# Constant matrix products put into TensorE's program at eight places of a two-block transformer kernel

## The chip, the cores and the metric

The kernel runs on one core of a Trainium2 chip. TensorE multiplies matrices, VectorE (DVE), ScalarE (ACT) and GpSimd (POOL) do the rest, SyncE (SP) issues most DMAs; each engine has its own program and they meet at semaphores. The metric is the device time of one execution in microseconds (us), lower is better. The profile comes from one execution.

## The reference

`first_block` runs two layers on a sequence of 256 tokens of width 1024: each is a norm, a mixer, a norm, a residual sum, and the same around a convolutional FFN. The mixer of layer 0 is dilated attention in 3 groups of 8 heads; that of layer 1 is the RG-LRU, a gated linear recurrence. `second_block` takes the result (the latent tokens) with 256 context tokens through an adaptive norm (shift, scale and gate come from a condition), a mixer of gated delta rule and retention, and a SwiGLU FFN:

```python
for layer in range(DEPTH):                      # first block
    h = rms_norm(x, norm_mix_pre[layer])
    h = dilated_attention_mixer(h, ...) if layer % 2 == 0 else rglru_mixer(h, ...)
    x = x + rms_norm(h, norm_mix_post[layer])
    h = conv_ffn(rms_norm(x, norm_ffn_pre[layer]), ...)
    x = x + rms_norm(h, norm_ffn_post[layer])
...
sh1, sc1, g1, sh2, sc2, g2 = adaln(c, ada_w[layer], ada_b[layer])     # second block
h_lat = modulate(rms_norm_2(x, norm_mix_g[layer]), sh1, sc1)
h_ctx = modulate(rms_norm_2(x_ctx, norm_mix_g[layer]), csh1, csc1)
y = hybrid_mixer(h_ctx, h_lat, ...)             # gated delta rule and retention, both directions
x = x + g1 * (y[:, CTX_LEN:] @ w_out[layer])
x = x + g2 * swiglu(modulate(rms_norm_2(x, norm_ffn_g[layer]), sh2, sc2), ...)
return rms_norm_2(x, final_g)
```

All of it is fp32.

## The kernel before

Each engine's program is one hand-written function that issues its work in a fixed order; waits on semaphores tie the programs together. All weights stream from HBM in 2 MB chunks through a ring, issued by SP in the order of use. The large products are made of three products of rounded parts: ScalarE rounds a weight tile to a high part (line 311), VectorE subtracts for the low part (line 315; line 346 does so for a residual's or mixer's activations, lines 266 and 271 for a norm's), and TensorE multiplies high by high, high by low and low by high. A "unit" is the set of products on one weight tile (128 x 1024); three buffers of parts run round, and ScalarE and VectorE take weight parts and evictions in the order in which their programs name them. So a unit starts when its parts, made ahead, and its activations are there. Lines 407 and 411 are the up projection of the FFN, 490 and 518 the input projections of the second and third mixer, 579 the output and down projections. Small products and attention are plain fp32 products through the helper `mm` (line 197).

TensorE's program for the first mixer follows a list, `attention_order()` (line 66). Its end reads

```python
s(6), a(0), t(6), a(1), ("H", 0, 0), s(7), o(6), w(0), w(1), t(7), w(2), o(7)]
```

where `s` is a head's scores, `t` the transposes of its probabilities (nine 128x128 blocks, line 2074), `o` the head's output, `w` a unit of the output projection `p_mix0`, and `a` a chunk of the condition's vectors (shift, scale, gate, line 2014). The probabilities of a head are made by ScalarE (exp) and VectorE (lines 1465 to 1467); the transposed blocks are copied out of PSUM by ScalarE (line 1073), as is the head's output (line 1076).

After each mixer and FFN there is a residual sum with a norm: VectorE adds and scales the residual (lines 637 and 645), GpSimd makes the reciprocal of the root (line 290), VectorE scales the rows (line 227), TensorE turns them (line 246), ScalarE and VectorE take the turned banks out as parts (lines 256, 266, 264, 271). `beside_norm(first, end, residual, norm)` is TensorE's part of that, five times: it places one or two chunks of the condition's vectors (`ada`) and their turns (`ada_turn`) into the waits, and the transposes of both row tiles (`norm.tensor`). The first-block norms `n_ffn0`, `n_mix1` and `n_ffn1` have no shift; `n_lat` and `n_ffn2` in the second block have one.

The RG-LRU (`lru_gate`, products with 256 columns) makes its gates between the units of `lin1`; then VectorE scans (lines 1575 to 1582) and the output projection `p_mix1` begins. In the second block, TensorE turns keys and queries of retention (`turn`, line 2158) and goes over to the steps of the recurrence: each of the first three starts with the products of the state, `heads(4 * d + 3, ...)` for the two directions, whose results GpSimd adds to the states (line 960). Before it, TensorE waits until ScalarE has evicted the last turned tile (`trans_done`, line 1234) and VectorE its token tiles.

Of the kernel before, what the change touches and what calls it, by code (L numbers as in the profile page):

```python
# [13 lines left out]
P = 128  # L14
# [93 lines left out]
def build_program(nc, A, out):  # L108
    ctx = ExitStack()
    with ctx:  # L110
# [1886 lines left out]

        @block.tensor
        def _(pe):
            pe.wait_ge(S_("rel_in"), 32)  # L2000
            for g in range(GROUPS):
                last = mm(ps[0:HEADS, g, 0:WLEN], relb[0:BUCKETS, HEADS * g:HEADS * (g + 1)], onehot[0:BUCKETS, g, :], True, True)
# [28 lines left out]
            for kind, a, g in ORDER:  # L2031
                if kind in "VK":
                    unit = UNIT[(kind, a, g)]
                    if unit >= 2:
                        pe.wait_ge(S_("proj_out"), unit - 1)
                    qkv0.tensor(pe, CHUNK[(kind, a, g)], (unit % 3, (unit + 1) % 3), n_mix0)
                elif kind == "A":
                    if a == 0:
                        pe.wait_ge(S_("proj_out"), 2 * len(proj))
                        pe.wait_ge(S_("sel_in"), 16)  # L2040
                    ada(a)
                    if a:
                        ada_turn(a - 1)
                elif kind == "W":
                    if a == 0:
                        pe.wait_ge(S_("ada_out"), ADA_EARLY)
                        pe.wait_ge(S_("logits"), HEADS)
                    p_mix0.unit(pe, a)
                elif kind == "H":
                    ada_turn(ADA_EARLY - 1)  # L2050
                elif kind == "S":

                    pe.wait_ge(S_("proj_out"), UNIT[("K", a // 2, 2)] + 2)
                    if a:
                        pe.wait_ge(S_("logits"), a)
                    q = QKb[(a // 2) % 2]
                    for gg in range(GROUPS):
                        mm(ps[:, 3 + gg, 0:256], q[:, gg, a % 2, P:2 * P], q[:, gg, 2 + a % 2, :], True, True)
                        last = mm(ps[:, 3 + gg, 256:384], q[:, gg, a % 2, 0:P], q[:, gg, 2 + a % 2, 0:P], True, True)
                    last.then_inc(S_("scores"), 1)  # L2060
                elif kind == "T":

                    pe.wait_ge(S_("probs"), a + 1)
                    blocks = [(gg, c) for gg in range(GROUPS) for c in (256, 0)] + [(gg, 128) for gg in range(GROUPS)]
                    for i, (gg, c) in enumerate(blocks):
                        n = i // 4

                        if i == 0 and a:
                            pe.wait_ge(S_("pT_out"), 3 * a)
                        if i == 4 and a:  # L2070
                            pe.wait_ge(S_("oT"), a)
                        if i == 8:
                            pe.wait_ge(S_("pT_out"), 3 * a + 1)
                        last = nc.tensor.transpose(ps[:, 6 + n % 2, (i % 4) * P:(i % 4 + 1) * P], L[a % 2][:, gg, c:c + P], ident)
                        if i % 4 == 3 or i == 8:
                            last.then_inc(S_("pT"), 1)
                else:
                    pe.wait_ge(S_("pT_out"), 3 * a + 3)
                    pe.wait_ge(S_("proj_out"), UNIT[("V", a // 4, 2)] + 2)
                    h4 = a % 4  # L2080
                    for gg in range(GROUPS):
                        mm(ps[:, 7, 0:P], V[:, 0, gg, h4, :], PT[:, 2 * gg, :], gg == 0, gg == GROUPS - 1)
                    for gg in range(GROUPS):
                        mm(ps[:, 7, P:S], V[:, 0, gg, h4, :], PT[:, 2 * gg + 1, :], gg == 0, False)
                    for gg in range(GROUPS):
                        last = mm(ps[:, 7, P:S], V[:, 1, gg, h4, :], PT[:, 6 + gg, :], False, gg == GROUPS - 1)
                    last.then_inc(S_("head_out"), 1)

            def beside_norm(first, end, residual, norm):

                pe.wait_ge(S_("out_gained"), TT * residual.index + 1)
                ada(first)
                pe.wait_ge(S_("out_gained"), TT * residual.index + 2)
                for i in range(first + 1, end):
                    ada(i)
                    ada_turn(i - 1)
                if end - first == 1:
                    ada_turn(first)
                norm.tensor(pe, [0])
                if end - first > 1:  # L2100
                    ada_turn(end - 1)
                norm.tensor(pe, [1])
                pe.wait_ge(S_("ada_out"), end)

            p_mix0.tensor(pe, 3)
# [25 lines left out]
            lru_gate(3, lgw)  # L2131
            pe.wait_ge(S_("lru_xc"), 4)
            lin1.tensor(pe, 3)
            p_mix1.tensor(pe)
            beside_norm(5, 7, r_mix1, n_ffn1)
            up_ffn1.tensor(pe, n_ffn1)
# [146 lines left out]
            for t in LATENT:  # L2283
                turn("rqT", t)
            trans_done(pe, "rqT", 3)
            pe.wait_ge(S_("tok_vector"), TT2 + 3 * TT)
            for step in range(STEPS):
                if step >= 2:
# [251 lines left out]
```

## Time and profile before

| | us |
|---|---|
| median of 3 runs | 1410.08 |
| lowest and highest run | 1407.02, 1410.38 |
| the profiled execution | 1408.05 |
| its span on the chip | 1406.1 |
| TensorE busy in it | 1321.2 |
| VectorE, ScalarE, GpSimd busy | 917.6, 683.7, 65.4 |

The span is the time from the first to the last instruction; 1.95 us lie around it. The profile gives the mean granted clock of TensorE as 0.982 of 2.4 GHz: nearly everywhere it is full, in some short stretches half. A record in the trace is one piece of work on an engine, and an instruction of the program can be more than one record. Ends of matmuls are modelled, so the durations of successive matmuls overlap: what a product costs in a row of products is the distance between starts.

### The profile page before, as it was taken

The numbers are of one execution on the slowest core, as the hardware profiler recorded it, in microseconds if no ns is written. First come the engines' busy times: TensorE is split into PE (matmuls) and PEld (weight loads), VectorE is DVE, ScalarE is ACT, GpSimd is POOL, SyncE is SP. The second block draws the span as 40 slices with busy tenths as digits, with TensorE's granted clock in tenths as the row PEclk, the third lists the DMA queues.
The fourth block names the chain that finished last, engine by engine and source line by source line (L and its number), as shares of the span: only waits on it lengthen the run. The fifth ranks groups of instructions, "written<-read, shape, count | busy, mean of one in ns | idle before, by whom it ended". The sixth has DMA issues, their size and how long they took to land.

```text
span 1406.1 us, 19176 instructions
## 1 busy us (share of the span) xinstructions
PE 1321.2 (94%) x7808; PEld 1136.3 (81%) x7808; DVE 917.6 (65%) x1409; ACT 683.7 (49%) x1060; POOL 65.4 (5%) x105
## 2 busy tenths in 40 slices
PE   7999999898999999989999999999988989999997
PEld 5899988777788887977888886777778987688885
DVE  4444543346888856676888877655987655666665
ACT  4444444344666655665666754253421114454553
POOL 1000000001000001000000000022022100000000
PEclk9999999999999999999999999999999999999999
DMA  9644334536555557437555545223440003655551
GB/s 362 249 153 163 120 120 142 211 134 243 183 181 180 179 187 276 151 120 285 179 192 199 199 175 215 93 88 120 145 130 1 2 1 120 240 180 180 186 202 61
DMA packets 31525, 230.16 MB, mean 164 GB/s; under 512 B 11168, under 2 KB 14624, under 8 KB 18512
## 3 DMA queue, kind: packets, MB, share of 16 engines
q1 hardware_dynamic: 25712, 218.27, 43.3%
q10 hardware_dynamic: 4720, 7.02, 1.4%
q0 software_dynamic: 1008, 3.67, 0.7%
q8 instruction: 61, 1.00, 0.3%
q14 instruction: 24, 0.20, 0.0%
HBM read 225.50 MB, written 3.44 MB: 163 GB/s over the span
## 4 chain that ended last, share of the span: by engine, by line
PE 80%; DVE 12%; ACT 5%; issue 2%; DMA 0%; POOL 0%; ACTq 0%; POOLq 0%; DVEq 0%
PE ps L407 17%; PE ps L579 14%; PE ps L197 11%; PE ps L458 10%; PE ps L411 9%; PE ps L546 5%; PE ps L449 5%; PE ps L518 4%; DVE parts L315 3%; PE ps L490 2%; ACT parts L311 1%; DVE arena L1479 1%; PE ps L2014 1%; ACT arena L1087 1%; DVE arena L1815 1%
## 5 line engine op out<-in xcount | busy, mean ns | idle before, releaser
L315 DVE TENSOR_TENSOR parts<-ring,parts 128x1024 fp32r<-128x1024 f32 x354 | 432.5, 1226 | 286.5 <-ACT parts L311 216.5
L311 ACT ACTIVATE parts<-ring 128x1024 fp32r<-128x1024 f32 x354 | 373.5, 1057 | 308.1 <-PE ps L411 105.5
L407 PE MATMUL ps<-hall,parts 128*128 128x512 f32 x1120 | 398.1, 399 | 8.9 <-DVE parts L315 3.9
L411 PE MATMUL ps<-hall,parts 128*128 128x256 f32 x1120 | 316.5, 283 | 0.0
L579 PE MATMUL ps<-parts 128*128 128x512 f32 x1128 | 263.9, 393 | 12.2 <-DVE parts L346 10.0
L407 PEld LDWEIGHTS ps<-hall,parts 128*128 128x128 f32 x1120 | 212.7, 190 | 60.9 <-issue 8.0
L579 PEld LDWEIGHTS ps<-parts 128*128 128x128 f32 x1128 | 211.1, 189 | 62.5 <-DVE parts L346 15.8
L411 PEld LDWEIGHTS ps<-hall,parts 128*128 128x128 f32 x1120 | 214.6, 192 | 0.0
L197 PE MATMUL ps<-arena 128*128 128x128 f32 (+2 forms) x1238 | 166.4, 294 | 22.9 <-DMA arena<-in_rel_bias 7.1
L197 PEld LDWEIGHTS ps<-arena 128*128 128x128 f32 (+1 forms) x1238 | 154.8, 196 | 32.2 <-issue 13.1
L458 PE MATMUL ps<-hall,parts 128*128 128x256 f32 x1152 | 140.4, 284 | 0.7 <-ACT arena L1051 0.7
L458 PEld LDWEIGHTS ps<-hall,parts 128*128 128x128 f32 x1152 | 138.7, 192 | 1.1 <-ACT arena L1051 1.1
L1479 DVE SCALAR_TENSOR_TENSOR arena<-arena,par 128x255 f32<-128x255 f32 (+1 forms) x192 | 80.0, 480 | 18.7 <-ACT arena L1087 17.9
L546 PE MATMUL ps<-parts,hall 128*128 128x512 f32 x336 | 83.0, 403 | 2.1 <-DVE parts L315 2.1
L546 PEld LDWEIGHTS ps<-parts,hall 128*128 128x128 f32 x336 | 63.5, 191 | 18.1 <-DVE parts L315 3.0
L449 PE MATMUL ps<-parts,hall 128*128 128x512 f32 x288 | 69.9, 403 | 4.5 <-DVE hall L266 2.5
L449 PEld LDWEIGHTS ps<-parts,hall 128*128 128x128 f32 x288 | 55.7, 195 | 18.0 <-ACT arena L1051 3.3
L518 PE MATMUL ps<-hall,parts 128*128 128x512 f32 (+1 forms) x288 | 59.5, 368 | 5.2 <-issue 2.8
L518 PEld LDWEIGHTS ps<-hall,parts 128*128 128x128 f32 x288 | 49.5, 197 | 14.1 <-issue 5.8
L287 POOL TENSOR_SCALAR smallp<-small 128x1 f32<-128x1 f32 x24 | 5.5, 228 | 1038.7 <-ACT arena L624 649.7
L1087 ACT ACTIVATE arena<-arena,par 128x256 f32<-128x256 f32 x96 | 49.6, 587 | 3.9 <-DVE arena L390 3.9
L490 PE MATMUL ps<-hall,parts 128*128 128x256 f32 x384 | 47.4, 285 | 1.5 <-DVE hall L266 1.3
(213 smaller groups left out, 1045.4 us busy)
## 6 DMA issues: line engine op xcount, KB each, us to landing
ring<-in_W SPq DMA_DIRECT2D x100, 2048.0 KB, 8.0
arena<-distance_tables SPq DMA_DIRECT2D x8, 384.0 KB, 7.6
gains<-in_gains POOLq DMA_DIRECT2D x5, 512.0 KB, 7.5
ring<-in_W SPq DMA_DIRECT2D x4, 512.0 KB, 8.9
arena<-in_gate_w ACTq DMA_DIRECT2D x1, 2048.0 KB, 10.2
matrices<-arena ACTq DMA_DIRECT2D x8, 256.0 KB, 2.8
x<-in_x SPq DMA_DIRECT2D x1, 1024.0 KB, 5.7
gates<-in_ada_gate_b POOLq DMA_DIRECT2D x2, 512.0 KB, 6.4
```

The costliest lines, as they stand in the source:

```text
L197: return nc.tensor.matmul(o, l, r, start=start, stop=stop)
L311: return nc.scalar.activation(unit_weights(n, 0, weights), weights, ACT.Copy)
L315: return nc.vector.tensor_tensor(unit_weights(n, 1, weights), weights, unit_weights(n, 0, weights), ALU.subtract)
L407: last = nc.tensor.matmul(ps[:, b, :].rearrange("p (a b) -> p a b", a=2), w[:, 0, :], hparts[:, :, k, :], start=k == 0, stop=False)
L411: last = nc.tensor.matmul(ps[:, b, 0:S], w[:, 1, :], hparts[:, 0, k, :], start=False, stop=k == KT - 1)
L449: last = nc.tensor.matmul(ps[:, banks[t], :], hparts[:, x_part, k, t * P:(t + 1) * P], parts[:, u % NPARTS, w_part, w0:w0 + 512], start=k ...
L458: last = nc.tensor.matmul(ps[:, banks[n // 2], (n % 2) * S:(n % 2 + 1) * S], parts[:, u % NPARTS, w_part, k * P:(k + 1) * P], hparts[:, x_ ...
L490: last = nc.tensor.matmul(ps[:, 4 + 2 * (i % 2) + n // 2, (n % 2) * S:(n % 2 + 1) * S], parts[:, u % NPARTS, w_part, k * P:(k + 1) * P], h ...
L518: last = nc.tensor.matmul(o, parts[:, u % NPARTS, w_part, k * P:(k + 1) * P], h, start=k == 0 and x_part == 1, stop=k == KT - 1 and w_part ...
L546: last = nc.tensor.matmul(ps[:, b, :], hall[:, t // TT, x_part, k, t % TT * P:(t % TT + 1) * P], parts[:, u % NPARTS, w_part, w0:w0 + 512] ...
L579: last = nc.tensor.matmul(ps[:, 2 * t + half, :], parts[:, n % NPARTS, x_part, D + t * P:D + (t + 1) * P], parts[:, n % NPARTS, w_part, w0 ...
L1479: last = v.scalar_tensor_tensor(dst, src, pcol("ffn_conv_w", (layer * 3 + tap) * 48 + ft), dst, ALU.mult, ALU.add)
```

## The change

A helper `constant_products(bank, times)` issues `times` products of the 128x128 identity with two constant 128x128 tiles (256 columns) into a PSUM bank. Nothing reads them, and each overwrites the one before. It is called at eight places, all in TensorE's program; nothing else is changed:

- ahead of the transposes of the last head (`t(7)`): 17
- in `beside_norm`: 3 behind the first chunk of vectors; 3 more where there is only one chunk (`n_ffn0`); 4 behind the transposes of the first row tile; behind those of the second 5, or 10 where the norm has a shift
- ahead of the second mixing output `p_mix1`: 16, behind an added wait for the ScalarE work that reads the bank
- ahead of retention's steps: 22, into the bank of the last turned tile

By the norms that is 15 + 12 + 12 + 17 + 17 = 73, and 128 in all.

```diff
+            def constant_products(bank, times):
+                for _ in range(times):
+                    mm(ps[:, bank, 0:2 * P], ident, cst[:, 0:2, :].rearrange("p a b -> p (a b)"), True, True)
...
                 elif kind == "T":
+                    if a == HEADS - 1:
+                        pe.wait_ge(S_("pT_out"), 3 * a)
+                        constant_products(6, 17)
                     pe.wait_ge(S_("probs"), a + 1)
...
                 pe.wait_ge(S_("out_gained"), TT * residual.index + 1)
                 ada(first)
+                constant_products((first + 1) % 2, 3)
                 pe.wait_ge(S_("out_gained"), TT * residual.index + 2)
                 for i in range(first + 1, end):
                     ada(i)
                     ada_turn(i - 1)
                 if end - first == 1:
                     ada_turn(first)
+                    constant_products(3, 3)
                 norm.tensor(pe, [0])
+                constant_products(3, 4)
                 if end - first > 1:
                     ada_turn(end - 1)
                 norm.tensor(pe, [1])
+                constant_products(3, 10 if norm.shift else 5)
                 pe.wait_ge(S_("ada_out"), end)
...
             lin1.tensor(pe, 3)
+            pe.wait_ge(S_("lru_tanh"), 6)
+            constant_products(0, 16)
             p_mix1.tensor(pe)
...
             trans_done(pe, "rqT", 3)
+            constant_products(turned_bank(TRANS.index(("rqT", 3))), 22)
             pe.wait_ge(S_("tok_vector"), TT2 + 3 * TT)
```

TensorE's queue from the last head's transposes to the first FFN: line, output, input, shape, and how often in a row (line numbers behind the change are higher by up to 15; 2074 and 2082 are the same transposes, 2014 and 2019 the same vectors).

```order
 L579 MATMUL ps<-parts 128x512 x24
-L2074 MATMUL ps<-cst,arena 128x128 x9
+L197 MATMUL ps<-cst 128x256 x17
+L2082 MATMUL ps<-cst,arena 128x128 x9
 L579 MATMUL ps<-parts 128x512 x12
 L197 MATMUL ps<-arena 128x128 x9
 L579 MATMUL ps<-parts 128x512 x60
-L2014 MATMUL ps<-ring,condT 32x512 x8
+L2019 MATMUL ps<-ring,condT 32x512 x8
+L197 MATMUL ps<-cst 128x256 x3
```

Units 0 and 1 of the output projection (x24) stand ahead, unit 2 (x12) and the head's output (x9) behind; the 17 products stand between units and transposes.

TensorE's queue at the norm of the second block, from the down projection of the second FFN to the projection of the third mixer (the two rows out of `sel,row` are the turns of the vectors):

```order
 L579 MATMUL ps<-parts 128x512 x144
-L2014 MATMUL ps<-ring,condT 32x512 x16
+L2019 MATMUL ps<-ring,condT 32x512 x8
+L197 MATMUL ps<-cst 128x256 x3
+L2019 MATMUL ps<-ring,condT 32x512 x8
 L197 MATMUL ps<-sel,row 128x2 x4
 L246 MATMUL ps<-cst,arena 128x128 x8
+L197 MATMUL ps<-cst 128x256 x4
 L197 MATMUL ps<-sel,row 128x2 x4
 L246 MATMUL ps<-cst,arena 128x128 x8
+L197 MATMUL ps<-cst 128x256 x10
 L518 MATMUL ps<-hall,parts 128x512 x96
```

The three products stand between the two chunks of vectors, the four and the ten behind the two sets of transposes; the order of what was there is the same.

TensorE's queue at the second mixer, between the last gate and the output projection:

```order
 L197 MATMUL ps<-arena 128x256 x16
 L490 MATMUL ps<-hall,parts 128x256 x96
+L197 MATMUL ps<-cst 128x256 x16
 L579 MATMUL ps<-parts 128x512 x96
-L2014 MATMUL ps<-ring,condT 32x512 x16
+L2019 MATMUL ps<-ring,condT 32x512 x8
```

The first row is two gates' 16 products, of the same shape as the added ones; the 16 constant products stand ahead of the output projection's first unit.

## Rows read from the trace of the kernel before

**Rows 1.** The page: busy time of the engines, and the chain by engine.

```profile
PE 1321.2 (94%) x7808; PEld 1136.3 (81%) x7808; DVE 917.6 (65%) x1409; ACT 683.7 (49%) x1060; POOL 65.4 (5%) x105
...
PE 80%; DVE 12%; ACT 5%; issue 2%; DMA 0%; POOL 0%; ACTq 0%; POOLq 0%; DVEq 0%
```

**Rows 2.** Line 197, gate products (min/median/max ns); the chain: start us, us, what.

```profile
L197 PE MATMUL ps<-arena x32: 377/379/381, 572.2 to 578.9; 128*128 128x256 f32 x32
...
590.82 6.91 PE ps L197 x32
```

**Rows 3.** Timeline, TensorE, ScalarE: start us, us, operation, [idle before it <-releaser].

```profile
278.90 1.46 PE L2074 MATMUL ps<-cst,arena 128*128 128x128 f32 x7 [4.14 <-DVE arena L1467]
...
298.33 1.03 PE L2074 MATMUL ps<-cst,arena 128*128 128x128 f32 x8
...
305.10 1.05 ACT L311 ACTIVATE parts<-ring 128x1024 fp32r<-128x1024 f32 x1
```

**Rows 4.** Timeline of TensorE at the norm behind the first mixer.

```profile
322.69 1.02 PE L197 MATMUL ps<-sel,row 128*128 128x2 f32 x8 [0.92 <-DVE arena L637]
324.44 1.09 PE L246 MATMUL ps<-cst,arena 128*128 128x128 f32 x8 [0.73 <-DVE arena L227]
326.66 1.65 PE L246 MATMUL ps<-cst,arena 128*128 128x128 f32 x8 [1.12 <-DVE arena L227]
329.03 0.77 PE L407 MATMUL ps<-hall,parts 128*128 128x512 f32 x1 [0.72 <-DVE hall L266]
...
329.81 0.63 PE L407 MATMUL ps<-hall,parts 128*128 128x512 f32 x1
...
330.45 0.63 PE L407 MATMUL ps<-hall,parts 128*128 128x512 f32 x1
```

**Rows 5.** Timeline of TensorE at the norms behind the first FFN and the second mixer.

```profile
541.71 1.92 PE L2014 MATMUL ps<-ring,condT 128*32 128x512 f32 x16 [0.61 <-DVE arena L637]
...
548.60 3.24 PE L490 MATMUL ps<-hall,parts 128*128 128x256 f32 x24 [1.31 <-DVE hall L266]
...
652.17 0.40 PE L407 MATMUL ps<-hall,parts 128*128 128x512 f32 x1
...
652.52 0.39 PE L407 MATMUL ps<-hall,parts 128*128 128x512 f32 x1
```

**Rows 6.** Timeline of ScalarE and TensorE ahead of the second mixing output.

```profile
595.40 0.48 ACT L1136 ACTIVATE arena<-ps,small 128x256 f32<-128x256 f32 x1
...
613.16 7.34 PE L579 MATMUL ps<-parts 128*128 128x512 f32 x24 [3.93 <-DVE parts L346]
621.37 3.94 PE L579 MATMUL ps<-parts 128*128 128x512 f32 x16 [0.88 <-DVE parts L346]
```

**Rows 7.** Timeline of TensorE at the second block's norm and the SwiGLU's.

```profile
862.27 5.04 PE L518 MATMUL ps<-hall,parts 128*128 128x512 f32 x14 [2.38 <-DVE hall L271]
...
1210.26 0.47 PE L407 MATMUL ps<-hall,parts 128*128 128x512 f32 x1 [2.38 <-DVE hall L271]
```

**Rows 8.** The chain of waits around retention's start.

```profile
1019.50 1.79 PE ps L197 x16
...
1036.26 3.65 issue
1039.91 3.77 PE ps L197 x16
```

**Rows 9.** Windows: length, busy us of each engine, granted clock, DMA share, GB/s.

```profile
327.00:334.00 7.00, 6.28 (x23) 5.19 (x22) 5.17 (x11) 3.03 (x8) 0.00 (x0) 0.51 0.49 183
613.80:617.20 3.40, 3.40 (x10) 2.62 (x9) 3.37 (x6) 2.39 (x4) 0.00 (x0) 0.50 0.00 0
...
1037.00:1043.80 6.80, 3.89 (x18) 3.92 (x19) 4.86 (x10) 0.00 (x0) 1.09 (x2) 0.50 0.44 104
1211.10:1217.90 6.80, 6.19 (x18) 4.53 (x18) 6.18 (x10) 1.93 (x2) 0.00 (x0) 0.50 0.45 193
200.70:204.10 3.40, 3.39 (x11) 2.94 (x12) 0.73 (x1) 0.73 (x2) 0.00 (x0) 0.51 0.28 120
```

## The prediction

> **What bounds the kernel now.** I read the page first: TensorE is busy 94% of the span, and the chain that ended last runs through it for 80% [rows 1]. So time added to TensorE's queue costs its full length wherever no wait covers it. What a wait covers is a question of single places, so the next views were the chain of waits and the timeline of TensorE around each of the eight places where products are added. In a timeline row the bracket is the idle time ahead of it and who ended it. Last I read the granted clock there: some stretches run at 1.2 GHz (0.50 or 0.51) behind a wait [rows 9], and filling those waits could save that time.
>
> **The price of one product.** It multiplies a 128x128 fp32 constant with 256 fp32 columns, through line 197. The trace has that shape in the gates of the second mixer: each record takes 377 to 381 ns from its start to its modelled end, and 32 records in a row take 6.91 us, 0.216 us apiece [rows 2]. But a record is not a product: the program issues 16 there (the gate's loops are 2 x 2 x 2, two gates in a row), so **a product is two records, 0.432 us**. A transpose against the identity is a single record (eight instructions, eight records [rows 4]), but the new products are no transposes. The 128 products are 55.3 us of TensorE at full clock. I take 0.432; the low bound, one record, is the first rival.
>
> The Trainium skill, page "FP8 and Floating Point Precision", section "TensorE Precision Notes", says true fp32 takes four passes through the array. Four passes of 256 columns, a column a cycle at 2.4 GHz, would be an estimate of 0.43 us a product by that page; the trace agrees with its two records of 0.216 [rows 2], and nothing in the sum needs it.
>
> **Place by place**, each a shift of the work behind it, in the order of the program.
>
> *Last head's transposes, 17 products, 7.34 us.* The wait ahead of transposes that the trace shows belongs to head 6: 4.14 us idle until DVE's probabilities [rows 3], and the change leaves that alone. Ahead of head 7 the output products and two units stand in the queue, and the transposes start at 298.33 with no idle bracket at all [rows 3]. The probabilities were ready before. The new wait ahead of the products is the one that the first transpose makes anyway. Nothing covers the products: **+7.34**. Behind them ACT copies the transposed blocks and next the output, and only then splits the next weights (at 305.10 [rows 3]), in order on its queue; so unit 4, which waits for those parts, shifts as well and returns nothing.
>
> *Norm behind the first mixer, 3 + 3 + 4 + 5.* TensorE idles 0.92, 0.73, 1.12 and 0.72 us there [rows 4]. Products of 1.30, 1.30, 1.73 and 2.16 us go in. Step by step, each set behind the later of its wait and the products, the second transposes come 1.0 late, and the five products behind them end at 330.7, where the FFN's first product started at 329.03. In exchange the half clock (0.51 from 327 to 334 [rows 9]) goes: the eight pairs of a unit are 0.64 apart there and 0.35 at full clock (the pitches of rows 4 and rows 5), 2.3 us back: **-0.6**.
>
> *Norm behind the first FFN, 3 + 4 + 5.* The wait is 0.61 [rows 5]; the next matmul could follow some 0.16 before a record's modelled end (379 ns less the 216 between records [rows 2]), so 1.30 us of products shift by 0.51. Between the two rows' transposes there is no idle, and 1.73 adds in full: the second transposes are 2.2 late. The evictions that the first unit waits for take 1.31 us of idle [rows 5], less than the five products' 2.16; unit 1 waits for DVE's split, which shifts with the transposes. No clock fell here in this execution, so nothing comes back: **+2.4**.
>
> *Ahead of the second mixing output, 16.* The added wait, for the third gate group's bank, was met at 595.9 [rows 6] and costs nothing. Idle 3.93 until DVE's parts at 613.16 [rows 6], products 6.91: the first unit starts 2.9 late, at full clock rather than 0.50 [rows 9], and ends some 1.2 late. The third unit waits for DVE until 621.37 anyway [rows 6] (a chain of scans that does not wait for TensorE), so nearly all of both effects vanishes there: **+0.15**.
>
> *Norm behind the second mixer, 3 + 4 + 5.* Same pattern as behind the first FFN, with the same 0.61 of wait and no fall of the clock: **+2.05**.
>
> *Norm of the second block, 3 + 4 + 10.* Again 0.61 and then no idle; the second transposes are 2.3 late. The wait behind them, 2.38 [rows 7], becomes 4.32 of products; but the norm's banks come one after the other at DVE's pace, shifted by 2.3, so the unit ends about 2.3 late, even at full clock (before, 14 records took 5.04 us there [rows 7], which is mostly the slow clock): **+2.3**.
>
> *Retention, 22, 9.50 us.* ACT's last eviction ends at 1036.26 and TensorE's first state products start at 1039.91 [rows 8]. The products end at 1045.76, 5.85 late. The half clock went over these state products: 16 records take 3.77, and 1.79 at full clock [rows 8], about 2 us back. What follows is GpSimd's update of the state and the second step; the first direction's update starts after half of those products, and by that what is left, 5.85 less 2, comes to about 4: **+4.2** with the gaps between the engines.
>
> *Norm ahead of the SwiGLU, 3 + 4 + 10.* The two vector products run on without a wait (the transposes follow one another without idle), so 1.30 + 1.73 shift the second transposes by 2.8 after a small gap. The wait of 2.38 [rows 7] is covered. Three pairs of the next unit ran at 1.2 GHz and gain 0.3 each: **+1.8**.
>
> The sum is 7.34 - 0.6 + 2.4 + 0.15 + 2.05 + 2.3 + 4.2 + 1.8 = **+19.6 us**. TensorE's work runs on behind each place, so I let it all reach the end: 1408.05 + 19.6 = 1427.7. The profiled execution lies 2 us below the median of 1410.08, inside the spread of the three runs, and I predict **1428**.
>
> **Rivals.** *A product costs one record, 0.216.* The trace has one record for one instruction, but only for transposes [rows 4]. All eight places shrink: +3.7 at the last head, -2.2 at the first norm, +0.9 and +0.7 at the next two, +0.2 at the third, 0 ahead of the mixing output and ahead of the SwiGLU, -0.5 at retention: +2.8, **1411**, within 0.3%. 5%.
>
> *Faster: the products are covered and only the clock is left.* Then the stretches of rows 9 run at 2.4 GHz: 2.3 at the first norm, 1 at the second block's norm, 2 at retention, 1.3 ahead of the SwiGLU, none at the mixing output: -6.6, **1401.5**. It would need a wait of 7 us ahead of the last head and of 9.5 at retention; the rows show none and 3.65. 3%.
>
> The Trainium skill, "TensorE: Matmul & The Clock Gate", section "Why this matters for your kernels", asks for TensorE to be kept busy and free of idle gaps between bursts, which speaks for this change; the rows agree that the clock falls behind the waits, but they also bound what it can return to 6.6 us, against 55 us of added work.
>
> *Part of the delay is taken up behind.* As at the mixing output, a later stretch that is bound by DVE or ACT may swallow a shift: at retention (+4.2, with DVE's own work behind it) and at the norms of the first FFN and the second mixer. If half of these 11 us goes and the last head's stays, the time is about **1421**. 17%. Still slower.
>
> *The clock falls elsewhere.* The stretches at half clock that no product touches (200.7, 279.2 and others) may lie otherwise in another execution, and a shift of 20 us moves what follows: a row such as 200.70 to 204.10 [rows 9] costs 1.7 us, so two either way give +-3.4 about the forecast; it belongs to its range.
>
> **How the numbers follow.** The forecast with the clock's spread, 1423 to 1432, has 72%; the absorption rival 17% (1416 to 1423), one record 5%, faster 3%, and 3% for a time above 1433. The range 1417 to 1433 leaves out about one in ten to two in ten. Measured against the median, 0.3% (4.2 us) is about what can be told from no change: slower 0.92 (forecast, absorption and above), same 0.05, faster 0.03.
>
> **What would show it.** In the profile after, line 197 gains 256 records out of the constant, 0.216 apart; TensorE's busy time rises by some 50 us; the row of head 7's transposes starts 7.3 us later relative to the unit ahead, while the 4.14 us ahead of head 6's stays; the brackets in rows 4 to 8 vanish; and the rows at half clock in rows 9 read 1.00, save 200.70 and the wait of head 6. The forecast is wrong if the constant's records number 128, if unit 4 of the first mixing output starts without the shift, or if the state products of retention start before 1045 on the old time scale.

## The result and the profile after

The changed kernel takes 1429.61 us (median of 4 runs, 1428.63 to 1431.41), the kernel before 1409.12 in the same session: a ratio of 1.0147 with a 95% interval of 1.0129 to 1.0165. That is +20.5 us (18.2 to 23.3 by the interval) where +19.6 was forecast from the profiled execution. The page of after: span, then busy time and number of records of each engine.

```profile
span 1429.6 us, 19688 instructions
...
PE 1364.2 (95%) x8064; PEld 1174.8 (82%) x8064; DVE 917.4 (64%) x1409; ACT 684.1 (48%) x1060; POOL 65.9 (5%) x105
```

Against [rows 1] TensorE has 256 more records and 43 us more busy time; the other engines are the same to 0.6 us. 128 instructions were added and 256 records came: the count that the forecast's price rests on. The view of line 197 at the last head (records; duration min/median/max in ns; first and last start in us):

```profile
L197 PE MATMUL ps<-cst x34: 378/379/380, 295.3 to 302.4; 128*128 128x256 f32 x34
```

17 products, 34 records, 379 ns each as in [rows 2]. Among their neighbours they stand like this in TensorE's timeline (start, duration, operation, how often, idle time ahead in brackets); the first row is head 6's transposes with the wait that was left alone:

```profile
275.87 1.09 PE L2082 MATMUL ps<-cst,arena 128*128 128x128 f32 x8 [4.14 <-DVE arena L1467]
...
289.71 5.71 PE L579 MATMUL ps<-parts 128*128 128x512 f32 x24 [0.68 <-issue]
295.27 7.50 PE L197 MATMUL ps<-cst 128*128 128x256 f32 x34
302.60 1.04 PE L2082 MATMUL ps<-cst,arena 128*128 128x128 f32 x8
303.95 0.33 PE L2082 MATMUL ps<-cst,arena 128*128 128x128 f32 x1 [0.31 <-ACT arena L1073]
304.04 3.02 PE L579 MATMUL ps<-parts 128*128 128x512 f32 x12
306.89 2.17 PE L197 MATMUL ps<-arena 128*128 128x128 f32 x18
```

From 295.27 to 302.60 are 7.33 us. There was no bracket at head 7 in [rows 3] and there is none now; the 4.14 us ahead of head 6 are still idle.

The norm behind the first FFN, same view, against [rows 5]:

```profile
541.10 1.92 PE L2019 MATMUL ps<-ring,condT 128*32 128x512 f32 x16
542.96 1.56 PE L197 MATMUL ps<-cst 128*128 128x256 f32 x6
544.45 1.92 PE L2019 MATMUL ps<-ring,condT 128*32 128x512 f32 x16
546.30 1.05 PE L197 MATMUL ps<-sel,row 128*128 128x2 f32 x8
547.22 1.07 PE L246 MATMUL ps<-cst,arena 128*128 128x128 f32 x8
548.12 1.89 PE L197 MATMUL ps<-cst 128*128 128x256 f32 x8
549.85 1.02 PE L197 MATMUL ps<-row,sel 128*128 128x512 f32 x2
550.71 1.04 PE L246 MATMUL ps<-cst,arena 128*128 128x128 f32 x8
551.59 2.32 PE L197 MATMUL ps<-cst 128*128 128x256 f32 x10
553.56 11.62 PE L490 MATMUL ps<-hall,parts 128*128 128x256 f32 x94
```

No bracket is left: TensorE goes from the vectors to the projection (line 490) without a gap, and that is the trouble, for the gaps were shorter than what fills them. The three products stand between two chunks of vectors that start 541.10 and 544.45: 3.35 us, where a chunk (1.92) with its wait (0.61) had taken 2.53.

Ahead of the second mixing output and at retention, against [rows 6] and [rows 8] (the last group is line 197's state products, 16 records as before):

```profile
613.61 7.07 PE L197 MATMUL ps<-cst 128*128 128x256 f32 x32
620.33 16.88 PE L579 MATMUL ps<-parts 128*128 128x512 f32 x72
...
1049.51 9.76 PE L197 MATMUL ps<-cst 128*128 128x256 f32 x44 [1.50 <-ACT arena L1234]
1059.11 1.95 PE L197 MATMUL ps<-arena 128*128 128x128 f32 x16
```

The clock did what the change is for. Windows over the same places as [rows 9] (length, busy us of PE, PEld, DVE, ACT, POOL, then the granted clock, DMA share and GB/s):

```profile
325.00:340.00 15.00, 15.00 (x94) 12.64 (x87) 10.33 (x17) 8.08 (x17) 3.10 (x7) 1.00 0.53 196
615.00:622.00 7.00, 7.00 (x34) 6.07 (x33) 5.83 (x10) 5.45 (x10) 0.00 (x0) 1.00 0.41 176
870.00:880.00 10.00, 10.00 (x53) 8.75 (x53) 8.04 (x16) 5.01 (x10) 0.00 (x0) 1.00 0.67 273
1049.00:1063.00 14.00, 13.21 (x74) 11.85 (x74) 7.08 (x16) 0.45 (x1) 2.46 (x3) 1.00 0.39 93
1224.00:1240.00 16.00, 15.18 (x81) 11.68 (x74) 12.59 (x19) 8.25 (x13) 0.00 (x0) 1.00 0.56 239
```

All five read 1.00. So the half clock is gone there, and the kernel is still 20 us slower. The Trainium skill, "TensorE: Matmul & The Clock Gate", section "Why this matters for your kernels", advises to keep TensorE busy without idle gaps; these rows agree that the clock then stays up. Behind head 6's wait, which the change leaves alone, two stretches of 3.4 us at half clock remain (from 277.0 and from 283.8).

**Where the time came from.** For each place I took the start of the same TensorE instruction in both traces, after less before, behind the place and ahead of it; the difference is what the place added. (Instructions are matched in order; the 256 new records are left out.) The last column is a second execution of the changed kernel, against the same first profile of the kernel before.

| place | forecast | change | its second execution |
|---|---|---|---|
| last head | +7.34 | +7.35 | +7.35 |
| norm behind the first mixer | -0.6 | -0.43 | -0.43 |
| norm behind the first FFN | +2.4 | +2.61 | +2.61 |
| second mixing output | +0.15 | 0.00 | +0.05 |
| norm behind the second mixer | +2.05 | +2.35 | +2.35 |
| norm of the second block | +2.3 | +2.62 | +2.62 |
| retention | +4.2 | +4.29 | +4.29 |
| norm ahead of the SwiGLU | +1.8 | +2.35 | +2.27 |
| sum | +19.6 | +21.1 | +21.1 |

The eight places account for the measured +20.5. The two spans differ by 23.5 (1429.6 against 1406.1); the other 2.4 us lie outside the places, in the FFNs and in stretches at half clock that no product touches. Between the second executions of the two kernels, below, such stretches make some 6 of 26.9 us.

### The profile page after: what moved, and what is told of

Same layout as the page of the kernel before. It is cut to its first block, busy times and chain, and to the rows that moved or that the text cites. A ratio compares the mean times of both kernels' runs of the same rounds, so it can differ in the third digit from the quotient of the medians.

```text
span 1429.6 us, 19688 instructions
## 1 busy us (share of the span) xinstructions
PE 1364.2 (95%) x8064; PEld 1174.8 (82%) x8064; DVE 917.4 (64%) x1409; ACT 684.1 (48%) x1060; POOL 65.9 (5%) x105
## 4 chain that ended last, share of the span: by engine, by line
PE 84%; DVE 10%; ACT 4%; issue 1%; DMA 0%; POOL 0%; ACTq 0%; POOLq 0%; DVEq 0%
PE ps L407 17%; PE ps L197 15%; PE ps L579 15%; PE ps L458 10%; PE ps L411 9%; PE ps L449 5%; PE ps L546 5%; PE ps L518 3%; PE ps L490 3%; DVE parts L315 3%; PE ps L2019 1%; ACT parts L311 1%; DVE arena L1479 1%; PE ps L246 1%; ACT arena L1087 1%
## 5 line engine op out<-in xcount | busy, mean ns | idle before, releaser
L411 PE MATMUL ps<-hall,parts 128*128 128x256 f32 x1120 | 314.8, 281 | 0.0
L197 PE MATMUL ps<-arena 128*128 128x128 f32 (+2 forms) x1238 | 163.0, 291 | 17.8 <-DMA arena<-in_rel_bias 7.0
L197 PEld LDWEIGHTS ps<-arena 128*128 128x128 f32 (+1 forms) x1238 | 151.8, 193 | 26.5 <-issue 7.8
L458 PE MATMUL ps<-hall,parts 128*128 128x256 f32 x1152 | 140.4, 284 | 0.7 <-ACT arena L1051 0.7
L197 PE MATMUL ps<-cst 128*128 128x256 f32 x256 | 59.1, 382 | 1.5 <-ACT arena L1234 1.5
L197 PEld LDWEIGHTS ps<-cst 128*128 128x128 f32 x256 | 47.2, 190 | 11.6 <-issue 4.2
```

The source lines that it names most:

```text
L197: return nc.tensor.matmul(o, l, r, start=start, stop=stop)
L411: last = nc.tensor.matmul(ps[:, b, 0:S], w[:, 1, :], hparts[:, 0, k, :], start=False, stop=k == KT - 1)
L458: last = nc.tensor.matmul(ps[:, banks[n // 2], (n % 2) * S:(n % 2 + 1) * S], parts[:, u % NPARTS, w_part, k * P:(k + 1) * P], hparts[:, x_ ...
```

## The experiments

**Each place by itself.** Three kernels hold only a part of the products, to see whether the parts add up or whether one shift hides in another. The first keeps the last head's. Against the changed kernel:

```diff
-                constant_products((first + 1) % 2, 3)
...
-                    constant_products(3, 3)
...
-                constant_products(3, 4)
...
-                constant_products(3, 10 if norm.shift else 5)
...
-            pe.wait_ge(S_("lru_tanh"), 6)
-            constant_products(0, 16)
...
-            constant_products(turned_bank(TRANS.index(("rqT", 3))), 22)
```

> Only the 17 products ahead of the last head's transposes stay; the other seven places are as before. Theory (0.432 us a product, nothing covers them, the shift reaches the end): +7.3 us on the kernel before, about 1416.5. Rival (a product is worth one record, 0.216 us): +3.7, about 1413. Rival (taken up by later waits in the first mixing output): under +2, about 1410. In the trace the head's transposes start 7.3 later than the units ahead of them, and the pairs of lines 407 and 411 in the three FFNs are 0.347 or 0.353 us apart: if that goes with how many instructions stand ahead, the first FFN differs from the kernel before.

Measured: 1413.94, ratio 1.0040 (1.0019 to 1.0062), that is +2.7 to +8.7 us. The interval holds the theory's +7.3 and also the 3.7 of one record a product, so the verdict is the trace's. Timeline of TensorE in this kernel:

```profile
295.55 7.50 PE L197 MATMUL ps<-cst 128*128 128x256 f32 x34
302.88 1.04 PE L2082 MATMUL ps<-cst,arena 128*128 128x128 f32 x8
...
309.10 3.02 PE L579 MATMUL ps<-parts 128*128 128x512 f32 x12
```

7.33 us from the products' start to the transposes, and by the same matching of instructions +7.35 at this place; the seven other places of the change are within 0.3 us of the kernel before, but for the norm of the second block: -0.8, with no half clock behind it in this execution although no product stands there. Nothing behind took the shift back: the third group of units starts at 309.10, as in the changed kernel relative to its transposes.

The second keeps the norms' 73 products:

```diff
-                    if a == HEADS - 1:
-                        pe.wait_ge(S_("pT_out"), 3 * a)
-                        constant_products(6, 17)
...
-            pe.wait_ge(S_("lru_tanh"), 6)
-            constant_products(0, 16)
...
-            constant_products(turned_bank(TRANS.index(("rqT", 3))), 22)
```

> Only the 73 products at the five norms stay. Theory: -0.6 + 2.4 + 2.05 + 2.3 + 1.8 = +8.0 us, about 1417. Rival (one record a product): -2.2 + 0.9 + 0.7 + 0.2 + 0 = -0.4, about 1409. Rival (half of it taken up behind the norms): +4, about 1413.

Measured: 1415.72, ratio 1.0062 (1.0041 to 1.0084), +5.8 to +11.8. Place by place -0.43, +2.61, +2.30, +2.62, +2.27, the same as in the whole change, +9.4 in sum. The rivals at 1409 and 1413 are outside the interval.

The third keeps the 16 and the 22; the block of the head and the four lines of the norms are taken out:

```diff
-                        constant_products(6, 17)
...
-                constant_products((first + 1) % 2, 3)
...
-                    constant_products(3, 3)
...
-                constant_products(3, 4)
...
-                constant_products(3, 10 if norm.shift else 5)
```

> Only the 16 products ahead of the second mixing output and the 22 ahead of retention stay. Theory: +0.15 and +4.2, about 1413.5; in the trace the first state products of retention end their wait 5.9 later, and the third unit of the mixing output starts when it did before. Rival (one record a product): 0 and -0.5, about 1408.5. Rival (the mixing output passes its 2.9 us on): about 1416.

Measured: 1416.26 by the median and 1.0039 (1.0016 to 1.0063) by the ratio, +2.3 to +8.9. In the trace the mixing output adds 0.01 and retention 4.29. The interval excludes the rival without a shift, at 1408.5; the rival at 1416 falls by the mixing output's row. So that place's products cost nothing although they make its first unit start 2.6 us late: 1.5 us come back in the first two units, which run at full clock now, and the other 1.1 vanish in the third unit's wait for VectorE, which was there before [rows 6]. The three kernels' places sum to 7.35 + 9.4 + 4.3 = 21.0, the whole change's 21.1: the parts add up.

**Half the products.** If it is the length that counts, half of it should be nearly free.

```diff
-                        constant_products(6, 17)
+                        constant_products(6, 8)
...
-                constant_products((first + 1) % 2, 3)
+                constant_products((first + 1) % 2, 1)
...
-                    constant_products(3, 3)
+                    constant_products(3, 1)
...
-                constant_products(3, 4)
+                constant_products(3, 2)
...
-                constant_products(3, 10 if norm.shift else 5)
+                constant_products(3, 5 if norm.shift else 2)
...
-            constant_products(0, 16)
+            constant_products(0, 8)
...
-            constant_products(turned_bank(TRANS.index(("rqT", 3))), 22)
+            constant_products(turned_bank(TRANS.index(("rqT", 3))), 11)
```

> All eight places, with about half the products: 8 at the last head, 1, 1, 2 and 2 (5 with a shift) at the norms, 8 and 11 at the other two. Theory (0.432 a product): 3.5 at the head, -2.2 at the first norm, about 0.9 at the next two and 0.5 and 0 at the others, 0 at the mixing output and -0.5 at retention: +3, about 1412, near what the whole change would give if a product were worth one record. Rival (the cost is not the products' length but the interruption): as the change itself, above 1425.

Measured: 1416.16, ratio 1.0041 (1.0023 to 1.0059), +3.2 to +8.3, with the forecast just below its lower end. By place: 3.46 at the last head, -2.02 at the first norm, 0.84, 0.66, 0.04 and 0.64 at the others, 0.01 at the mixing output and -0.46 at retention: +3.2, near the forecast of 3; the rest of the measured difference lies outside the places. Retention, +4.29 with all products, gains 0.46 with half of them, and the first norm goes from -0.43 to -2.02. Not the interruption is the cost but its length.

**The same two kernels once more.** In the first profiles the shift also moved in long stretches without any change, in the FFNs: steadily, over 130 us. There the products of lines 407 and 411 alternate without a gap; the mean distance between the starts of one 407 and the next was 0.3532 us in the first FFN of the kernel before and 0.3467 in its second. Does that belong to the code or to the execution? Both kernels ran again with no edit.

> The kernel before, unchanged, in another execution with a profile. In the executions seen so far the pairs of lines 407 and 411 are 0.347 or 0.353 us apart, for a whole FFN at a time. If that belongs to the code (where its instructions lie), the three FFNs read 0.353, 0.347, 0.347 as in the first profile of this kernel; if it belongs to the execution, they read otherwise, and the stretches at half clock that no wait was changed at lie elsewhere too. Either way the places of the change take as long as in the first profile, to 0.1 us, but for the half clock at the norms and at retention.

> The changed kernel, unchanged, in another execution with a profile. Theory: the shifts at the eight places are those of the first profile (7.35 at the last head, 2.6 at the norm behind the first FFN, 4.3 at retention) to 0.1 us; the time differs by the half-clock stretches elsewhere and by the spacing of the FFN pairs, which read 0.347, 0.353, 0.353 in the three FFNs if they belong to the code and otherwise if they belong to the execution.

Measured: 1407.15 and 1433.97 in single runs. The view of windows inside the three FFNs, line 407 alone (length, PE busy us and number of products, PEld, granted clock, DMA share, GB/s), first of the kernel before, then of its second execution:

```profile
390.00:460.00 70.00, 70.00 (x199) 37.20 (x198) 1.00 0.51 181
690.00:760.00 70.00, 70.00 (x204) 37.75 (x203) 1.00 0.53 185
1250.00:1320.00 70.00, 70.00 (x203) 37.77 (x202) 1.00 0.54 195
```

```profile
390.00:460.00 70.00, 70.00 (x203) 37.77 (x202) 1.00 0.55 190
690.00:760.00 70.00, 70.00 (x203) 37.88 (x202) 1.00 0.55 195
1250.00:1320.00 70.00, 70.00 (x203) 37.85 (x203) 1.00 0.53 190
```

In the first FFN 199 products in 70 us, then 203, from the same program at the same granted clock. Of the 36 FFN stretches of the 12 profiles of this study 22 have the wide distance (0.352 to 0.353), 14 the narrow one, in seven of the eight mixes that three FFNs can have. So one program shows both, and where its instructions lie does not fix the distance. Whether added products make the wide one more frequent is not shown: the kernel before has it in 1 of 6 stretches, the changed kernel in 4 of 6, the other eight kernels in 17 of 24. It is worth 384 pairs x 0.0064 = 2.5 us an FFN, so up to 7 us between two executions of the same kernel; in the first pair of profiles the three FFNs made about -1.8, +2.4 and +2.2. With half-clock stretches, some of which lie elsewhere each time (3.4 us long, so at most 1.7 us each), this can make up a good part of the spread of the kernel before, which ran from 1398.7 to 1414.3 us; how much is not shown, as only profiled executions tell the distance. What sets the distance stays open. The places' shifts vary little: against the first profile of the kernel before, those of the second execution are the last column of the table above. Against its second profile, the shifts at the second block's norm and ahead of the SwiGLU are +1.43 and +3.13, because the kernel before had another share of half clock there; the other six agree to 0.2 us.

**The products at the head that waits.** One token of the change is altered:

```diff
-                    if a == HEADS - 1:
+                    if a == HEADS - 2:
                         pe.wait_ge(S_("pT_out"), 3 * a)
                         constant_products(6, 17)
```

> The change with its 17 products moved from head 7's transposes to head 6's, where the trace of the kernel before shows a wait of 4.14 us. Theory: 7.34 us of products against the 4.14 of wait and some 0.16 of a record's modelled end, so +3.0 there in place of +7.35, and 1 to 2 back from half clock behind that wait: about 1424. Rival (the place does not matter, 7.3 us are added to a queue that is full): about 1429.

Measured: 1420.88, ratio 1.0112 (1.0065 to 1.0159), that is 1416.8 to 1430.0. The interval holds the theory's 1424 and the rival's 1429 alike, so the trace decides. Timeline of TensorE:

```profile
272.32 1.92 PE L2019 MATMUL ps<-ring,condT 128*32 128x512 f32 x16
274.18 7.61 PE L197 MATMUL ps<-cst 128*128 128x256 f32 x34
281.62 1.04 PE L2082 MATMUL ps<-cst,arena 128*128 128x128 f32 x8
...
292.58 5.73 PE L579 MATMUL ps<-parts 128*128 128x512 f32 x24 [1.00 <-issue]
298.15 1.03 PE L2082 MATMUL ps<-cst,arena 128*128 128x128 f32 x8
```

The bracket of 4.14 is gone, and head 7's transposes follow their units without products. The stretch from the wait to the units is 0.33 us longer than in the kernel before, where the same products cost 7.35 at head 7. From the vectors to the transposes it is 281.62 - 272.32 = 9.30 us against 6.07 before, 3.2 more; the other 2.9 came back from two half-clock stretches (279.2 and 286.1) that had followed the wait, more than the 1 to 2 expected.

**Counts that fit.** The trace gives for each wait how many products of 0.432 us go in. This kernel has 53 instead of 128:

```diff
-                    if a == HEADS - 1:
+                    if a == HEADS - 2:
...
-                        constant_products(6, 17)
+                        constant_products(6, 9)
...
-                constant_products((first + 1) % 2, 3)
+                constant_products((first + 1) % 2, 2 if first == 2 else 0 if first == 10 else 1)
...
-                    constant_products(3, 3)
+                    constant_products(3, 2)
...
-                constant_products(3, 4)
+                constant_products(3, 2 if first == 2 else 0)
...
-                constant_products(3, 10 if norm.shift else 5)
+                constant_products(3, 5 if norm.shift else 2 if first == 2 else 3)
...
-            constant_products(0, 16)
+            constant_products(0, 9)
...
-            constant_products(turned_bank(TRANS.index(("rqT", 3))), 22)
+            constant_products(turned_bank(TRANS.index(("rqT", 3))), 8)
```

> Counts cut so that at 0.432 us a product each fits its wait in the kernel before: 9 ahead of head 6's transposes and none at head 7's; at the norms 2, 2, 2, 2 behind the first mixer, 1, 0, 3 behind the first FFN and the second mixer, 1, 0, 5 in the second block, 0, 0, 5 ahead of the SwiGLU; 9 ahead of the second mixing output and 8 ahead of retention. Theory: no place gets later by over 0.2 us and the half clock goes at the first norm (2 to 3.5), the second block's norm (0.8), retention (1 to 2), the SwiGLU's norm (0.7) and head 6 (1 to 2): about 7 us below the kernel before, 1401. Rival (so few products leave the clock as it falls before): the time of the kernel before, 1408. Rival (the products delay the work behind them even inside a wait): slower than before by 2 to 5.

Measured: 1400.34 (12 runs), kernel before 1407.66; ratio **0.9962, 0.9938 to 0.9987**, so 2 to 9 us faster than the kernel before. At retention the timeline reads

```profile
1026.96 3.72 PE L197 MATMUL ps<-cst 128*128 128x256 f32 x16 [1.50 <-ACT arena L1234]
1030.54 2.05 PE L197 MATMUL ps<-arena 128*128 128x128 f32 x16
```

and the windows over head 6, the first norm, the second block's norm, retention and the SwiGLU's norm:

```profile
264.00:281.00 17.00, 15.60 (x105) 10.96 (x104) 4.83 (x10) 6.85 (x14) 0.00 (x0) 1.00 0.79 267
313.00:326.00 13.00, 12.36 (x77) 8.67 (x76) 10.76 (x17) 8.13 (x18) 3.10 (x7) 1.00 0.71 268
845.00:862.00 17.00, 16.78 (x98) 12.05 (x95) 13.89 (x23) 10.25 (x19) 1.76 (x5) 1.00 0.78 292
1021.00:1034.00 13.00, 11.22 (x74) 9.77 (x73) 11.86 (x27) 4.03 (x8) 4.17 (x4) 1.00 0.69 226
1194.00:1203.00 9.00, 7.51 (x40) 5.42 (x39) 8.56 (x15) 6.26 (x11) 0.05 (x1) 1.00 0.98 418
```

All read 1.00; but the first window ends ahead of a stretch at half clock, 281.7 to 285.1 (0.51), so behind head 6 only one of two such stretches has gone. Against the first profile of the kernel before: -2.17 at head 6, -2.04 at the first norm, -0.86 at the second block's, -1.62 at retention, -0.77 ahead of the SwiGLU; 0.01 and -0.03 at the other two norms and 0.01 at the mixing output. The sum is -7.5. The second profile of the kernel before shows how far such numbers depend on which stretch at half clock one compares with: without any product its norm of the second block was 1.19 later and its SwiGLU norm 0.86 earlier than in the first. Over all profiles of kernels without products at a place, head 6 stays within 0.03 us of the first profile (nine profiles), the first norm within 0.2 and retention within 0.3 (five each), but the second block's norm goes from -0.83 to +1.19 and the SwiGLU's from -0.86 to 0. So -2.2, -2.0 and -1.6 carry the verdict, and the two small ones are not shown.

**Which of the fitted places pay.** First those behind which the clock had fallen and which showed a gain (35 products; the diff is against the 53), then the three others alone (17); one product at the second block's norm is in neither. The mixing output is among the three: the clock had fallen there too, but its third unit waits for VectorE.

```diff
-                constant_products((first + 1) % 2, 2 if first == 2 else 0 if first == 10 else 1)
+                constant_products((first + 1) % 2, 2 if first == 2 else 0)
...
-                constant_products(3, 5 if norm.shift else 2 if first == 2 else 3)
+                constant_products(3, 5 if norm.shift else 2 if first == 2 else 0)
...
-            pe.wait_ge(S_("lru_tanh"), 6)
-            constant_products(0, 9)
```

> Of the cut counts only the places behind which the clock fell in the profile of the kernel before and which showed a gain: 9 ahead of head 6's transposes, 2, 2, 2, 2 at the norm behind the first mixer, 5 behind the second transposes of the second block's norm and of the SwiGLU's, 8 ahead of retention. Theory: the gain of the version with all cut counts, about 1400 to 1402, and place by place -2.2, -2.0, -0.9, -0.8 and -1.6 us. Rival (it is the sum of activity, not these places): a third of the gain goes, 1404.

```diff
-                    if a == HEADS - 2:
-                        pe.wait_ge(S_("pT_out"), 3 * a)
-                        constant_products(6, 9)
...
-                constant_products((first + 1) % 2, 2 if first == 2 else 0 if first == 10 else 1)
+                constant_products((first + 1) % 2, 1 if first in (3, 5) else 0)
...
-                    constant_products(3, 2)
...
-                constant_products(3, 2 if first == 2 else 0)
...
-                constant_products(3, 5 if norm.shift else 2 if first == 2 else 3)
+                constant_products(3, 3 if first in (3, 5) else 0)
...
-            constant_products(turned_bank(TRANS.index(("rqT", 3))), 8)
```

> The other cut counts alone: 1 and 3 at the norms behind the first FFN and behind the second mixer, 9 ahead of the second mixing output. Theory: nothing, within 0.1 us at each of these places, since the clock did not fall at the norms and the mixing output's third unit waits for VectorE anyway: the time of the kernel before, about 1408. Rival (filling waits pays wherever it is done): 1 to 2 us below.

Measured: 1402.28, ratio 0.9962 (0.9941 to 0.9984) for the first, 1407.95, ratio 0.9990 (0.9975 to 1.0006) for the others alone. The places of the first are -2.85, -2.00, -0.87, -1.62, -0.77; those of the others 0.01, -0.03 and 0.00. The times alone do not decide: the first interval (1400.7 to 1406.8) holds its rival's 1404 too, and the second (1405.5 to 1409.9) its rival's 1 to 2 us. By the places all of the gain stands in the few; the others' kernel also shows -0.75 ahead of the SwiGLU, where it has no product, so that number cannot be credited to the products in the first either. The product of the two ratios, 0.9952, agrees with the whole fitted version's within its interval.

**The half clock over all twelve profiles.** Each place stands in some of the kernels with products and in some without. Behind head 6's wait the nine without show two stretches of 3.4 us at half clock each; of the three with products one (the 53) shows one, the others none. At the other five waits behind which the clock had fallen, five profiles are without products and seven with. Without, the first norm and retention show 6.8 us at half clock in all five, the mixing output and the SwiGLU's norm 3.4 or 6.8 in all five, and the second block's norm 3.4 or 6.8 in three of five. With products, no profile shows any at these five places. So the products do remove it, the 8 or 9 of the small counts as the 16 or 22; what that saves is another matter, 1.6 us at retention and nothing at the mixing output.

## Why the prediction was right, step by step

- **The price, 0.432 us.** Right: 128 instructions left 256 records, 7.33 us for 17 products. The rival of one record a product fell with that. The gate products of the same shape in [rows 2], with the instruction count of the program beside the record count of the trace, gave it. One sign came out short: TensorE's busy time rose by 43.0 us, not by some 50. The work that no longer runs at half clock may be the difference (47.6 us of such stretches ahead of the last product before, 23.8 after); that was not separated.
- **The last head is not covered.** Right to 0.01 us, and the largest single term. The 4.14 in [rows 3] belong to head 6; moved there, the same 17 products delay the transposes by 3.2 us, of which 2.9 come back from the clock.
- **The half clock goes.** Right: all touched windows read 1.00 after. What that is worth without any delay, the fitted version shows at two places: 2.0 at the first norm and 1.6 at retention, where the rival that took only the clock had 2.3 and 2 (and 2.2 at head 6, which the change does not touch). The 1 and 1.3 that this rival had at the second block's norm and the SwiGLU's are not shown.
- **The norms.** Direction and place were right; the terms were too small: 2.4, 2.05, 2.3 and 1.8 against 2.61, 2.35, 2.62 and 2.35. The step is the price of the three products between the two chunks of vectors. I let the first product start 0.16 before the modelled end of the vectors' records and gave three products 1.30, so 1.76 + 1.30 = 3.06 us from chunk to chunk (3.04 ahead of the SwiGLU, where the chunks had followed each other without a wait); it is 3.35 at each of the four norms with two chunks. In the rows of the norm behind the first FFN above, the products begin 1.86 us behind the chunk's first record, and they take 544.45 - 542.96 = 1.49 us until the next chunk instead of 1.30. So going from the vectors' products to the full ones and back costs about 0.3 us more than the products; the four products between transposes cost their plain 1.73 (548.12 to 549.85). Why is not shown. Ahead of the SwiGLU 0.55 is missing and this explains 0.3 of it; the first unit also gave back less than forecast (0.8 us instead of 1).
- **The mixing output.** +0.15 forecast, 0.00 measured, by the path that was forecast: the first unit starts 2.6 late (2.9 forecast), the first two units end 1.1 late (1.2 forecast) because they run at full clock, and the third unit's wait for VectorE swallows that. In the rows after, the units run without a stop from 620.33; the third no longer waits, and it starts when it would have anyway.
- **Retention.** 4.2 against 4.29; the state products start 5.99 late (5.85 forecast) and 1.7 of that come back (2 forecast). They start at 1059.11 and run at full clock, 16 records in 1.95 us by their row instead of the 3.77 of [rows 8].
- **The sum reaches the end.** Right, and it was the assumption with the highest rival (17%): the parts tested alone add to 21.0 us, the whole change shows 21.1 by its places, and its time rose by 20.5. The +13 of that rival is outside the interval. The rival was also mis-summed: the three places that it names make 4.2 + 2.4 + 2.05 = 8.65 us, not 11, so half of them would have given about 1423.5, and the forecast's own lower end is 1423.
- **The clock elsewhere.** I allowed 3.4 us for stretches that no product touches. That some of them move from one execution to another was right (the one at 200.7 is in six of the twelve profiles); the distances in the FFNs, up to 7 us, add to the spread, and I did not know of them.
- **What was luck.** The rise came within 1 us of the forecast (20.5 against 19.6) although the places sum to 1.5 us more than forecast, and the two pairs of profiles differ by 23.5 and 26.9 us. The places are what bears the forecast out; the nearness of the totals is in part chance.

## What to carry to other kernels

Filling a wait with useless products costs what the filling is longer than the wait, less what the clock gives back behind it; here that was 1.6 to 2.9 us at the places where it is shown. That is a sum to be made at each place, in records of the trace and not in instructions: here one of the added instructions is two records. Look whether the wait is where the filling goes: the wait was at head 6 and the filling at head 7. And filling a wait behind which the clock falls to half pays nothing if the work behind it has to wait for another engine soon after, as the mixing output's third unit did for VectorE.

## What the runs showed of the hardware

- Without any change in the program, and at a granted clock of 1.00, alternating products of 512 and 256 columns run at 0.3467 us or at 0.353 us a pair, mostly for the whole of an FFN (130 us) at a time; in four profiles the distance changed once, some 60 pairs into the first FFN. Which of the two it is changes from execution to execution and from FFN to FFN. Cause not found.
- Some waits are followed by the same stretch at 1.2 GHz in every execution (6.8 us behind the first norm and at retention in all five profiles without products there), others not: at the second block's norm the kernel before had 3.4 us of it in one profile and 6.8 in the other, and two kernels without products there had none. At a wait of the second kind a single pair of profiles cannot say what a product is worth; the shifts that do not come from the clock repeat to 0.1 us.
- The granted clock behind a wait goes with what TensorE does in it, also where nobody reads the results: behind retention's wait it reads 1.00 in all seven profiles with 8 to 22 constant products in that wait.
